# VectorE squares one token tile and makes two low halves before the position steps, in a hybrid decoder layer

### Which function is being tuned?

```python
def rms_norm(x, g):
    y = x * lax.rsqrt(jnp.mean(x * x, axis=-1, keepdims=True) + EPS)
    return y * g

def swiglu_ffn(h, w_gu, w_down):
    gate, up = jnp.split(h @ w_gu, 2, axis=-1)
    return (jax.nn.silu(gate) * up) @ w_down

x += 0.5 * swiglu_ffn(rms_norm(x, ffn1_norm), ffn1_w_gu, ffn1_w_down)      # D_FF = 2816
h = rms_norm(x, mix_norm)
q, k, v, c, b, u, g_attn, g_conv = split(h @ w_in)                        # 6656 columns
a = sliding_window_gqa(q, k, v, positions, rel_bias, sinks)               # window 128, bucketed bias of q_pos - k_pos
c = b * conv3_causal(c * u)
x += (sigmoid(g_attn) * a + sigmoid(g_conv) * c) @ w_out
x += cross_attention(rms_norm(x), rms_norm(mem))                          # 256 memory tokens, 4 heads
x += 0.5 * swiglu_ffn(rms_norm(x), ffn2_w_gu, ffn2_w_down)
out = rms_norm(x)                                                         # all (1, 1024, 1024) float32
```

### What does the change do?

VectorE makes the low halves of blocks 6 and 7 after the first and the second position step, in place of after the distances and after `near`. It then squares the halo tile itself (one `scalar_tensor_tensor` with an accumulated sum, written into the still unused `sil`), takes the reciprocal of the root, and goes on with the distances; the low half of block 8 moves from the end of the position steps to behind the distances. ScalarE squares tile 1 alone and takes the root of both once both sums are there. The counts of `squared` further on are one less.

```diff
@@ -208,7 +208,7 @@
         tab_high = sem("tab_high")
 
         rooted, rstd_made = sem("rooted"), sem("rstd_made")
-        squared = sem("squared")
+        squared, halo_squared = sem("squared"), sem("halo_squared")
         qscale_made = sem("qscale_made")
         diag_made, rbc_mm, rbc_made = sem("diag_made"), sem("rbc_mm"), sem("rbc_made")
         h_high, h_low = sem("h_high"), sem("h_low")
@@ -850,7 +850,11 @@
             emitted = HALVED
             keep(RAW)
             e.wait_ge(x_in, 16)
-            square_root((0, 1), 0, xs, 0)
+            e.activation(junk[:, :], xs[:, 1, :], ACT.Square, accum_out=ss[:, 1:2]).then_inc(squared, 1)
+            e.wait_ge(squared, 1)
+            e.wait_ge(halo_squared, 1)
+            e.wait_ge(eps_made, 1)
+            e.activation(rstd[:, 0, 0:2], ss[:, 0:2], ACT.Sqrt, bias=epst[:, 0:1], scale=1.0 / D).then_inc(rooted, 1)
 
             def ffn(f):
                 tiles = tiles_of(f)
@@ -1148,30 +1152,37 @@
                     steps += len(made)
                     e.wait_ge(pos_step, steps)
 
+                def square_halo():
+                    e.wait_ge(x_in, 16)
+                    e.scalar_tensor_tensor(out=sil[:, :, :, :].rearrange("p a b n -> p (a b n)"), in0=xs[:, 0, :], scalar=1.0,
+                                           in1=xs[:, 0, :], op0=ALU.mult, op1=ALU.mult, accum_out=ss[:, 0:1]
+                                           ).then_inc(halo_squared, 1)
+
                 e.wait_ge(pos_in, 16)
                 step(e.tensor_scalar(ihigh[:, :], ipos[:, :], 16, None, ALU.arith_shift_right),
                      e.tensor_scalar(ilow[:, :], ipos[:, :], POS_HIGH - 1, None, ALU.bitwise_and))
+                keep(SPLIT + 1)
                 step(e.tensor_copy(fhigh[:, :], ihigh[:, :]), e.tensor_copy(flow[:, :], ilow[:, :]))
+                keep(SPLIT + 2)
+                square_halo()
+                reciprocal(0, (0, 1), 1)
                 for d, f in ((dhigh, fhigh), (dlow, flow)):
                     step(*[e.tensor_scalar(d[:, tok(t)], f[:, 0:P], f[:, 3 * P + 1 + t:3 * P + 2 + t], 1.0,
                                            ALU.subtract, ALU.mult) for t in range(2)],
                          e.tensor_scalar(d[:, KEYS:], f[:, P:3 * P], f[:, 3 * P:3 * P + 1], -1.0,
                                          ALU.subtract, ALU.mult))
-                keep(SPLIT + 1)
+                keep(SPLIT + 3)
                 step(e.tensor_scalar(wrap[:, :], dhigh[:, :], -0.5 * POS_HIGH, float(POS_HIGH), ALU.is_lt, ALU.mult))
                 step(e.tensor_tensor(dhigh[:, :], dhigh[:, :], wrap[:, :], ALU.add))
                 step(e.scalar_tensor_tensor(out=dhigh[:, :], in0=dhigh[:, :], scalar=float(POS_HIGH), in1=dlow[:, :],
                                             op0=ALU.mult, op1=ALU.add))
                 e.tensor_scalar(near[:, :], dhigh[:, 0:KEYS], -1.0, float(WINDOW), ALU.max, ALU.min
                                 ).then_inc(rel_made, 1)
-                keep(SPLIT + 2)
-                reciprocal(0, (0, 1), 1)
 
                 step(e.tensor_scalar(wrap[:, KEYS:], dhigh[:, KEYS:], float(WINDOW), 1.0, ALU.is_lt, ALU.mult))
                 step(e.scalar_tensor_tensor(out=wrap[:, 0:KEYS], in0=dhigh[:, KEYS:], scalar=0.0, in1=wrap[:, KEYS:],
                                             op0=ALU.is_ge, op1=ALU.mult))
                 step(e.tensor_scalar(mask[:, :], wrap[:, 0:KEYS], -1.0, MASKED, ALU.add, ALU.mult))
-                keep(SPLIT + 3)
 
             def one_hot(r):
 
...
```

More of the change, by code:

```diff
@@ L873, in ffn @@
                         e.wait_ge(mem_in, 32)
-                        square_root((0, 1), 4, memtok, 2)
+                        square_root((0, 1), 4, memtok, 1)
                     if f == 0 and c == MEM_AT + 2:
@@ L894, in _ @@
             e.wait_ge(x_added, ADDED[1])
-            square_root((0, 1), 1, xs, 4)
+            square_root((0, 1), 1, xs, 3)
             mk_evac(2)
@@ L1003, in _ @@
             high_turned(2, 3, x_bank(3))
-            square_root((1,), 2, xs, 6)
+            square_root((1,), 2, xs, 5)
             def xq_evac(c):
@@ L1055, in _ @@
                     high_turned(3, p, x_bank(p))
-            square_root((1,), 3, xs, 7)
+            square_root((1,), 3, xs, 6)
             ffn(1)
@@ L1060, in _ @@
                 e.wait_ge(x_added, ADDED[3] + half + 1)
-                e.wait_ge(squared, 8 + half)
+                e.wait_ge(squared, 7 + half)
                 e.activation(junk[:, hs(half)], xs[:, 1, hs(half)], ACT.Square, accum_out=ss[:, half:half + 1]
                              ).then_inc(squared, 1)
-            e.wait_ge(squared, 10)
+            e.wait_ge(squared, 9)
             e.wait_ge(half_squares, 1)
@@ L1425, in _ @@
             add_residual(3, 1, 0.5)
-            e.wait_ge(squared, 9)
+            e.wait_ge(squared, 8)
             e.tensor_scalar(rstd[:, 5, 0:1], ss[:, 0:1], 1.0 / D, EPS, ALU.mult, ALU.add).then_inc(half_squares, 1)
```

### What does the profiler show before the change?

One profiled execution on the slowest core, in us unless ns is written; L12 is line 12 of the kernel. 1 busy time (PEld: TensorE's weight loads), 2 busy tenths in 40 slices (PEclk: granted clock), 3 DMA queues, 4 the chain that ended last, 5 costly groups with the idle time before them and its releaser, 6 DMA issues.

```text
span 509.3 us, 8378 instructions; the slowest of 8 cores (505.3 to 509.3 us)
## 1 busy us (share of the span) xinstructions
PE 492.7 (97%) x2528; PEld 414.4 (81%) x2528; DVE 384.0 (75%) x494; ACT 330.2 (65%) x471; POOL 35.7 (7%) x66
## 2 busy tenths in 40 slices
PE   6889999999999999999999999999999999999995
PEld 5678888888888888988999888888888778768783
DVE  1778656776987778566988987985944979789894
ACT  3677344346445434488787888777764797778783
POOL 0103210110110000101121001100000000000000
PEclk9799999999999999999999999999999999999998
DMA  6999988546655745538967787897899789999971
GB/s 147 330 331 267 319 263 270 156 161 221 175 178 186 248 129 207 201 107 301 287 220 247 241 264 237 271 322 276 246 329 332 205 297 255 343 333 326 323 275 42
DMA packets 35243, 125.67 MB, mean 247 GB/s; under 512 B 4288, under 2 KB 4672, under 8 KB 34816
## 3 DMA queue, kind: packets, MB, share of 16 engines
q1 hardware_dynamic: 33504, 120.34, 72.6%
q0 software_dynamic: 1408, 4.46, 3.7%
q10 hardware_dynamic: 288, 0.34, 0.2%
HBM read 124.53 MB, written 0.59 MB: 246 GB/s over the span
## 4 chain that ended last, share of the span: by engine, by line
PE 72%; DMA 14%; DVE 5%; issue 4%; ACT 3%; SPq 0%; DVEq 0%; ACTq 0%
PE bank L422 20%; PE bank L424 19%; PE bank L423 19%; DMA raw<-in_weights 14%; PE bank L462 4%; DVE wsp L1082 3%; PE bank L463 2%; ACT wsp L803 1%; PE bank L645 1%; PE bank L525 1%; PE bank L488 1%; PE bank L749 1%; PE bank L631 1%; PE bank L543 1%; PE bank L730 1%
## 5 line engine op out<-in xcount | busy, mean ns | idle before, releaser
L803 ACT ACTIVATE wsp<-raw 128x1024 fp32r<-128x1024 f32 x214 | 222.6, 1058 | 102.8 <-PE bank L424 82.3
L1082 DVE TENSOR_TENSOR wsp<-raw,wsp 128x1024 fp32r<-128x1024 f32 x214 | 253.1, 1225 | 20.8 <-ACT wsp L803 19.6
L422 PE MATMUL bank<-wsp,hT 128*128 128x512 f32 x376 | 150.4, 400 | 6.6 <-DVE wsp L1133 4.6
L424 PE MATMUL bank<-wsp,hT 128*128 128x512 f32 x376 | 147.6, 392 | 0.0
L423 PE MATMUL bank<-wsp,hT 128*128 128x512 f32 x376 | 147.3, 392 | 0.0
L422 PEld LDWEIGHTS bank<-wsp,hT 128*128 128x128 f32 x376 | 71.0, 189 | 25.7 <-issue 11.9
L424 PEld LDWEIGHTS bank<-wsp,hT 128*128 128x128 f32 x376 | 71.0, 189 | 15.3
L423 PEld LDWEIGHTS bank<-wsp,hT 128*128 128x128 f32 x376 | 71.3, 190 | 13.6
L422 PE MATMUL bank<-wsp,actT 128*128 128x512 f32 x132 | 53.6, 406 | 0.3 <-DVE actT L1117 0.3
L424 PE MATMUL bank<-wsp,actT 128*128 128x512 f32 x132 | 52.1, 395 | 0.0
L423 PE MATMUL bank<-wsp,actT 128*128 128x512 f32 x132 | 52.1, 394 | 0.0
(11 more groups left out here) (172 smaller groups left out, 552.2 us busy)
## 6 DMA issues: line engine op xcount, KB each, us to landing
raw<-in_weights SPq DMA_DIRECT2D x217, 512.0 KB, 6.9
ahead<-in_weights SPq DMA_DIRECT2D x3, 1024.0 KB, 12.0
rep<-rel_dram POOLq DMA_DIRECT2D x32, 64.0 KB, 5.1
xs<-in_x SPq DMA_DIRECT2D x1, 1024.0 KB, 18.2
memtok<-in_mem POOLq DMA_DIRECT2D x1, 1024.0 KB, 11.6
memx<-in_memT POOLq DMA_DIRECT2D x1, 1024.0 KB, 17.2
early<-in_xT SPq DMA_DIRECT2D x3, 256.0 KB, 9.4
raw<-in_weights SPq DMA_DIRECT2D x2, 256.0 KB, 4.9
```

Source lines behind the costliest of these rows:

```text
L422: pe.matmul(o, lhs[0], rhs[0], start=start, stop=False)
L424: return pe.matmul(o, lhs[1], rhs[0], start=False, stop=stop)
L803: e.activation(wsp[:, n % SPLIT, 0, :], come(n), ACT.Copy).then_inc(high_made, 1)
L1082: e.tensor_tensor(wsp[:, n % SPLIT, 1, :], come(n), wsp[:, n % SPLIT, 0, :].bitcast(F32), ALU.subtract).then_inc(low_made, 1)
```

### What were the times without the change?

| what | value |
| --- | --- |
| time, median of 3 | 512.12 us (511.56 to 517.79) |
| profiled execution | 511.02 us, span 509.3 us |
| TensorE busy | 492.7 us (97%) |
| VectorE busy | 384.0 us (75%) |
| ScalarE busy | 330.2 us (65%) |
| GpSimd busy | 35.7 us (7%) |
| chain that ended last, TensorE's share | 72% |

### Did it help?

The kernel now needs 0.89% more time.

The changed kernel took 516.85 us (median of 20 runs) against 512.8 us of the kernel before on the same chips; the ratio is 1.0089, 95% interval 1.0072 to 1.0105. That is 4.6 us slower (0.0089 x 512.8), with 3.7 to 5.4 by the interval, inside the predicted range. A few executions of most kernels were disturbed (a lower clock on some cores, 15 us and more longer): they stand in the medians, and the ratios leave them out.

The account below looks back on a forecast made before the run. TensorE, busy for 97% of the span, was taken to set the time, with nothing later absorbing a longer wait. 512.1 + 2.75 (later product) + about 1 (clock) = 515.9 us, between 513.6 and 518.4.

Parts of the forecast that it names:

- the clock's term: Behind TensorE's longer pause, the clock may fall: some 3 us at half speed, another 1.5 us, 55% chance.
- ScalarE's shorter chain: ScalarE squares one tile, not two: root and reciprocal about 1.1 us earlier, winning TensorE 1.1 us if that alone counted.
- VectorE's later product: First feed-forward chunk's gated product, behind 6.7 us of VectorE's steps after the reciprocal: at 39.1 us, 2.75 us later.

Follow-up runs that it names:

- the early low halves alone: Changed kernel with ScalarE squaring both tiles, the reciprocal back behind `near` and block 8's low half behind the mask: 511.87 us, ratio 1.0005 to the kernel before.

### Why was the prediction right, with the clock's term mis-sized?

**What bounds the kernel.** The forecast took TensorE's order as the bound and said that nothing later would absorb a delay. Right: TensorE is busy 96% of the span after the change and does not idle between 50 and 350 us. Its wait ahead of the first chunk's transposes was to grow from 1.41 to about 4.2 us; on the same core, the slowest, it measured 4.54 us, and 4.56 on the mean core.

**The main cause.** After the change VectorE stands still for x and for the root (0.43 and 0.95 us on the slowest core) while distances, wrap, mask and block 8's low half, 6.5 us from first to last, are still ahead of the first chunk's product in its program. The product starts 9.48 us after x on the mean core, against 6.97 before. TensorE's transposes start 2.5 us later for it, and its waits, which had been three short ones on most cores, become one pause of 4.56 us, behind which the granted clock is at half speed for a while: what follows takes another 2.8 us.

Four runs show it. With the early low halves kept, ScalarE squaring both tiles and the reciprocal back behind the distances and `near`, so that VectorE never stands for x or the root, the kernel took 511.87 us, a ratio of 1.0005 (0.9993 to 1.0016) to the kernel before. That edit takes back more than one thing: the early reciprocal, VectorE's squares and the place of block 8's low half. With the squares alone taken back, the product started 10.33 us after x, later than in the changed kernel, so the squares are not what delays it. With squares and early reciprocal kept, and wrap, `near` and mask steps moved behind the product, it started 5.41 us after x. With the changed kernel's pause filled with matmuls of ones the transposes started no sooner, the clock stayed at 1.00, and what follows them took 471.3 us in place of 474.3.

The Trainium skill's page "TensorE: Matmul & The Clock Gate", section "Architectural detail: the array is 16× 32×32, not 1× 128×128", calls VectorE's queue strictly first in, first out. The trace agrees: the SiLU is done at 33.87 us and its product starts at 38.40 us, behind steps that it does not need.

**ScalarE's shorter chain.** The forecast had root and reciprocal come 1.1 us earlier, and called it worthless unless VectorE followed. On the slowest core, counted from x, the root did come 1.1 us earlier (1.40 against 2.54 us), but the reciprocal only 0.7 us (2.20 against 2.94). The SiLU started 1.7 us sooner on the mean core (4.15 us after x against 5.87), more than forecast, as before the change the reciprocal, too, had stood behind VectorE's steps (ScalarE waited 0.77 us for it on core 0). None of it reached TensorE.

**VectorE's later product.** The forecast was 2.75 us. On the slowest core, from which it was worked out, it was 3.4 us counted from x's arrival (9.33 against 5.97). Of the 0.6 us that were missing, the reciprocal's smaller gain is 0.4 (0.7 us in place of 1.1), and the stretch from the reciprocal's end to the product is the rest: 6.96 us (31.44 to 38.40) in place of 6.7, with 0.39 us of idle time right ahead of the product. On the mean core the product came 2.5 us later. That the forecast lies near this is luck: core 2 was not typical before, as on six other cores VectorE was already behind and TensorE waited for its low halves too.

**The clock.** This term was mis-sized. The forecast was 1.5 us with a chance of 55%, about 1 us in the sum, for some 3 us at half speed. It was read from a stretch at the start where part of the slow time fell into TensorE's own waits. All eight cores fell: over 30 to 52 us six had a clock of 0.84 and two 0.92. Behind the transposes' start the matmuls ran at half speed for 3.0 to 6.0 us, 4.7 on the mean core, which is 2.3 us lost (half of 4.7); what follows the transposes took 2.8 us longer. The other 0.5 us is not explained. The forecast's sum of 3.8 us became 2.5 + 2.8 = 5.3 us in the profiled executions, and 4.6 us (3.7 to 5.4) in the timed ones.

**What was not foreseen** is that the change also did what it looks made for: the waits of 1.50 and 0.50 us for the low halves of blocks 6 and 7 (core 0) went away. The forecast, read on core 2 alone, had TensorE wait once in this stretch. Their going brought nothing, as TensorE then only came sooner to the same product and stood there in one piece.

### What carries over to other kernels?

In an engine that works in program order, a wait put early costs all the independent work that stands behind it: put the work first and the wait where its result is next needed. Count from the event that all cores share (here x's arrival) and look at more than the slowest core, since its waits need not be the typical ones. Several short waits of TensorE gathered into one can cost clock that they did not cost apart. With the early low halves alone this was about 1 us in the profiled execution (472.4 against 471.5 us behind the transposes' start), too little to show in the times. Read the granted clock of the stretch behind every pause before and after.

### What did the runs show of the hardware that was not expected?

A pause and the clock behind it do not go strictly together. Over the cores of all these profiled executions no pause up to 1.84 us ahead of the transposes changed the clock; between 1.98 and 3.31 us some cores kept 1.00 (at 2.07, 2.40 and 3.15 us, and at 2.27 and 2.37 us behind the idle matmuls of ones) and others fell to 0.92 or 0.84 over 22 us (at 1.98, 2.94 and 3.20 us); of those above 3.5 us none kept it. A fall lasts longer than the first matmuls: core 0 of the kernel after was at half speed for some 5 us behind its transposes' start, and core 2 for 6.0 us.

One kernel took almost 26 us longer than the kernel before (537.39 against 511.67 us): the changed kernel with both squares on ScalarE. In its profiled execution four cores, two of each die, went on at a granted clock of 0.81 from about 48 to about 210 us while the other four had 1.00, and all five timed executions took 536.8 to 538.6 us. In two of the five it was the four cores of one die (4 to 7), in two others cores 2, 3, 6 and 7, in one cores 2 to 7, each time with spans of 531 to 537 us and a mean clock of 0.93 or 0.94. The page "TensorE: Matmul & The Clock Gate" of the Trainium skill, section "Seeing it yourself", tells of a peak-current limiter that takes a whole die to 13/16 of the clock, 0.81, when three of its cores run dense matmuls. The level agrees; in the profiled execution two cores of a die had it and two had not. Why that kernel met it in each of its executions stays open. Its pauses ran up to 7.97 us, against 5.87 in the kernel after, but the core with the 7.97 us was not among the four, and whether the pauses are the cause was not tried. The cost of the change can therefore not be read from that kernel's time.
